# Moving sixteen projection chunks from the stick-breaking stage into the delta-rule stage of a hybrid decoder layer

**Profile.** One profiled execution on the slowest core, in us unless ns is written; L12 is line 12 of the kernel. 1 busy time (PEld: TensorE's weight loads), 2 busy tenths in 40 slices (PEclk: granted clock), 3 DMA queues, 4 the chain that ended last, 5 costly groups with the idle time before them and its releaser, 6 DMA issues. The chain is left out here.

```text
span 2429.4 us, 24673 instructions
## 1 busy us (share of the span) xinstructions
PE 2024.9 (83%) x9310; PEld 1250.2 (51%) x9310; DVE 581.8 (24%) x1035; ACT 518.8 (21%) x890; POOL 221.0 (9%) x203
## 2 busy tenths in 40 slices
PE   5999998999979898876999498777887777777774
PEld 4888885777757685765877233222222222222221
DVE  4212122233355574642221300000000000000000
ACT  4222222343333433333222111000000000000000
POOL 0000000000012232240000000000000000000000
PEclk8999999999989898988999599889999889999998
DMA  5343331333332021054531899999999999999993
GB/s 208 106 135 113 115 121 53 112 115 107 90 113 96 30 66 52 9 147 141 175 106 38 348 377 413 413 416 414 411 413 408 387 394 393 400 388 400 411 409 147
DMA packets 146139, 558.10 MB, mean 230 GB/s; under 512 B 22980, under 2 KB 47655, under 8 KB 93735
## 3 DMA queue, kind: packets, MB, share of 16 engines
q1 hardware_dynamic: 128342, 508.07, 53.7%
q0 software_dynamic: 17744, 49.32, 6.6%
HBM read 526.90 MB, written 63.96 MB: 243 GB/s over the span
## 5 line engine op out<-in xcount | busy, mean ns | idle before, releaser
L2033 PE MATMUL ps<-e_raw,x 128*64 128x512 f32 x2016 | 507.7, 656 | 172.3 <-DMA e_raw<-in_w 171.0
L2033 PEld LDWEIGHTS ps<-e_raw,x 128*64 128x64 f32 x2016 | 149.1, 150 | 517.8 <-issue 273.9
L2042 PE MATMUL ps<-e_raw,e_hT 128*64 128x512 f32 x1008 | 225.6, 597 | 23.5 <-DMA e_raw<-in_w 22.7
L432 PE MATMUL ps<-hT_hi,w_hi 128*128 128x512 f32 x512 | 200.6, 392 | 6.8 <-DVE w_lo L409 6.8
L433 PE MATMUL ps<-hT_lo,w_hi 128*128 128x512 f32 x512 | 200.4, 391 | 0.0
L434 PE MATMUL ps<-hT_hi,w_lo 128*128 128x512 f32 x512 | 200.2, 391 | 0.0
L179 PE MATMUL ps<-hT_hi,f_hi 128*128 128x512 f32 x384 | 158.6, 413 | 2.7 <-PEq L88 2.7
L1987 DVE SCALAR_TENSOR_TENSOR e_hid<-ps,e_mid_r,e_act 128x512 f32<-128x512 f32 x16 | 12.0, 751 | 602.8 <-PE ps L2033 602.8
L2042 PEld LDWEIGHTS ps<-e_raw,e_hT 128*64 128x64 f32 x1008 | 69.0, 137 | 168.9 <-issue 121.1
L180 PE MATMUL ps<-hT_lo,f_hi 128*128 128x512 f32 x384 | 153.1, 399 | 0.0
L181 PE MATMUL ps<-hT_hi,f_lo 128*128 128x512 f32 x384 | 153.0, 398 | 0.0
(11 more groups left out here) (325 smaller groups left out, 2431.4 us busy)
## 6 DMA issues: line engine op xcount, KB each, us to landing
e_raw<-in_w SPq DMA_DIRECT2D x378, 1024.0 KB, 19.5
w_raw<-in_w_in SPq DMA_DIRECT2D x32, 1024.0 KB, 5.1
f_raw<-in_w_in SPq DMA_DIRECT2D x48, 512.0 KB, 3.9
o_raw<-in_w_o SPq DMA_DIRECT2D x16, 1024.0 KB, 5.6
proj_scratch<-p_stage POOLq DMA_DIRECT2D x8, 1024.0 KB, 8.8
s_qkv<-proj_scratch SPq DMA_DIRECT2D x8, 768.0 KB, 6.0
proj_scratch<-f_stage SPq DMA_DIRECT2D x12, 512.0 KB, 4.8
d_raw<-proj_scratch SPq DMA_DIRECT2D x8, 768.0 KB, 7.5
```

The costliest lines, as they stand in the source:

```text
L432: nc.tensor.matmul(out, hi[:, ch % 2, k, w], hT_hi[:, kt, :], start=kt == 0, stop=False)
L2033: mm = nc.tensor.matmul(ps[HALF[u], bank, :], xT[:, k, HALF[u]], w[:, u, j * FE:(j + 1) * FE], start=k == 0, stop=k == KT - 1)
L2042: mm = nc.tensor.matmul(ps[HALF[u], YB + c, :], hT[:, k, HALF[u]], w[:, u, c * FE:(c + 1) * FE], start=k == 0, stop=k == KC - 1)
```

**Old kernel.**

- time, median of 3 runs: 2434.7 us (2432.59 to 2443.4)
- profiled execution: its own time / its span: 2431.04 us / 2429.4 us
- granted TensorE clock, mean over the span: 0.929
- PE / DVE / ACT busy over the span: 83% / 24% / 21%
- third stick pair, 560 to 632 us: PE busy, granted clock: 69.76 of 72.00 us, 0.98
- delta prologue, 697 to 746 us: PE busy, granted clock: 35.49 of 49.00 us, 0.79
- first delta pair, 746 to 848 us: PE busy, granted clock: 88.82 of 102.00 us, 0.93
- second delta pair, 848 to 950 us: PE busy, granted clock: 87.05 of 102.00 us, 0.90

**Computes.**

```python
def hybrid_mixer(h, w_in, q_norm_w, k_norm_w, conv_w, a_log, dt_bias, out_norm_w, w_o):
    proj = h @ w_in
    ...
    o_sb = stick_breaking_attention(sb_q, sb_k, sb_v)
    ...
    qkv = jax.nn.silu(causal_depthwise_conv(proj[..., OFF_GDN_QKV:OFF_GDN_Z], conv_w))
    gq = l2_normalize(heads(qkv[..., :GDN_WIDTH], GDN_HEADS))
    gk = l2_normalize(heads(qkv[..., GDN_WIDTH:2 * GDN_WIDTH], GDN_HEADS))
    gv = heads(qkv[..., 2 * GDN_WIDTH:], GDN_HEADS).astype(jnp.float32)
    gz = proj[..., OFF_GDN_Z:OFF_GDN_A].reshape(b_, s_, GDN_HEADS, GDN_HEAD_DIM)
    ...
    o_gdn = chunk_gated_delta_rule(gq, gk, gv, log_decay, beta)
    o_gdn = rms_norm(o_gdn, out_norm_w) * jax.nn.silu(gz.astype(jnp.float32))
    ...
    return jnp.concatenate([o_sb, o_gdn], axis=-1) @ w_o

def reference(x, norm1_w, w_in, ...):
    x = x + hybrid_mixer(rms_norm(x, norm1_w[l]), w_in[l], ...)
    x = x + hierarchical_moe(rms_norm(x, norm2_w[l]), w_group[l], ...)
```

**Modification.** The filler's 48 chunks stay 48. The stick stage takes 16 of them instead of 32: four a pair. The delta stage takes 32 instead of 16: eight in the prologue instead of four, and eight instead of four in each of the first three pairs; the last pair has none, as before. In a stick pair the chunks now stand one between the logits, one behind them, one behind all four cumulations, and one behind the transposes for the next pair. In a delta pair the first four stay where they were; the new four stand behind the first of the six inversion levels, behind the last level, behind the first `vnew` matmuls of the scan, and behind the scan ahead of the sum of squares of the output. The units are put in another order so that each pair's tiles are ready in time, and the load queue asks for a pair's z tiles later in the pair. (In the diff, hunk headers are shortened, and hunks that only rename an index are left out.)

```diff
@@ -132,10 +132,8 @@
         self.staged, self.stored = sem("f_staged"), sem("f_stored")
-        pairs = range(HEADS // 2)
-        self.units = [TILE_GV, TILE_GV + 2]
-        self.units += [kind + 2 * i for i in (2, 3) for kind in (TILE_GQ, TILE_GK, TILE_GV)]
-        self.units += [TILE_GZ + 2 * i for i in pairs]
+        self.units = [TILE_GV, TILE_GV + 2, TILE_GQ + 4, TILE_GK + 4, TILE_GV + 4, TILE_GZ, TILE_GZ + 2]
+        self.units += [TILE_GQ + 6, TILE_GK + 6, TILE_GV + 6, TILE_GZ + 4, TILE_GZ + 6]
         self.chunks = 4 * len(self.units)
@@ -513,15 +511,13 @@
             for i in range(PAIRS):
-                for c in range(8):
-                    fill.load(sp, io, i * 8 + c + F_RAW)
+                for c in range(4):
+                    fill.load(sp, io, i * 4 + c + F_RAW)
                     if c == 1 and i:
-                        fill.store(sp, io, i * 2 - 1)
-                    if c == 2 and i + 1 < PAIRS:
+                        fill.store(sp, io, i - 1)
+                    if c == 1 and i + 1 < PAIRS:
                         load_qkv(i + 1)
-                    if c == 5:
-                        fill.store(sp, io, i * 2)
-            fill.store(sp, io, PAIRS * 2 - 1)
+            fill.store(sp, io, PAIRS - 1)
 
...
@@ -571,21 +567,16 @@
                 log_part(i, 1)
-                fill.split_hi(nc, act, i * 2, 1, first)
+                fill.split_hi(nc, act, i, 1, first)
                 log_part(i, 2)
                 log_part(i, 3)
                 split(i, 2)
                 if more:
                     for u in range(2):
                         square(i + 1, u)
-                weights(i, 0)
-                weights(i, 1)
+                for n in range(NT):
+                    weights(i, n)
                 split(i, 3)
-                weights(i, 2)
-                split(i, 4)
-                fill.out(nc, act, ps, i * 2, first)
-                weights(i, 3)
-                split(i, 5)
                 if more:
@@ -594,9 +585,8 @@
                     nc.scalar.copy(m_hi[u][:], ps[:, 3 * u, :]).then_inc(mhi_done[u], 1)
-                for c in (6, 7, 8):
-                    split(i, c)
-                fill.out(nc, act, ps, i * 2 + 1)
+                split(i, 4)
+                fill.out(nc, act, ps, i, first)
 
...
@@ -657,14 +647,13 @@
                 softplus(i, 3)
-                for c in (2, 3, 4, 5):
+                for c in (2, 3):
                     split(i, c)
                 for u in range(2):
                     dve.wait_ge(mhi_done[u], i + 1)
                     nc.vector.tensor_tensor(m_lo[u][:], ps[:, 3 * u, :], m_hi[u][:].bitcast(F32),
                                             ALU.subtract).then_inc(mlo_done[u], 1)
-                for c in (6, 7, 8):
-                    split(i, c)
+                split(i, 4)
 
...
@@ -725,13 +714,9 @@
                 products(i, 1)
-                cumulate(i, 0)
-                cumulate(i, 1)
+                for n in range(NT):
+                    cumulate(i, n)
                 products(i, 2)
-                cumulate(i, 2)
-                products(i, 3)
-                cumulate(i, 3)
-                products(i, 4)
                 for u in range(2):
@@ -742,12 +727,10 @@
                     mm.then_inc(o_done[u], 1)
-                products(i, 5)
                 if more:
                     for u in range(2):
                         turn_v(i + 1, u)
-                products(i, 6)
-                products(i, 7)
+                products(i, 3)
 
...
@@ -820,7 +804,7 @@
         NLV = len(LV)
-        UNIT = len(fill.units) - PAIRS
+        UNIT = len(fill.units) - 2 * PAIRS
 
@@ -872,16 +856,23 @@
             sp.dma_start(dtb[:], io.dt_bias.broadcast_to([P, HEADS])).then_inc(par_in, 16)
-            for c in range(4):
+            for c in range(8):
                 fill.load(sp, io, UNIT * 4 + c + F_RAW)
-            fill.store(sp, io, UNIT)
+                if c == 5:
+                    fill.store(sp, io, UNIT)
+            fill.store(sp, io, UNIT + 1)
             for i in range(PAIRS):
+                unit = UNIT + 2 * (i + 1)
+                if i + 1 < PAIRS:
+                    load(i + 1)
+                    for c in range(6):
+                        fill.load(sp, io, unit * 4 + c + F_RAW)
+                    fill.store(sp, io, unit)
                 load_z(i)
                 if i + 1 < PAIRS:
-                    load(i + 1)
-                    for c in range(4):
-                        fill.load(sp, io, (UNIT + i + 1) * 4 + c + F_RAW)
-                    fill.store(sp, io, UNIT + i + 1)
+                    for c in (6, 7):
+                        fill.load(sp, io, unit * 4 + c + F_RAW)
+                    fill.store(sp, io, unit + 1)
                     store_mix(i)
...
@@ -996,13 +990,17 @@
             square(0, 1)
+            fill.split_hi(nc, act, UNIT + 1, 0)
             load_exp_and_ln(nc)
+            fill.out(nc, act, ps, UNIT)
+            fill.split_hi(nc, act, UNIT + 1, 1)
             for u in range(2):
                 for n in range(2):
                     ln_sums(0, u, n, 3 * u + 1 + n)
                 rsqrt_sums(0, u)
-            fill.split_hi(nc, act, UNIT + 1, 0)
-            fill.out(nc, act, ps, UNIT)
+            for c in (2, 3, 4):
+                fill.split_hi(nc, act, UNIT + 1 + c // 4, c)
+            fill.out(nc, act, ps, UNIT + 1)
 
@@ -1011,8 +1009,8 @@
                 if more:
-                    fill.split_hi(nc, act, i + (UNIT + 1), 1)
-                    fill.split_hi(nc, act, i + (UNIT + 1), 2)
+                    split(i, 1)
+                    split(i, 2)
                 for u in range(2):
@@ -1020,21 +1018,24 @@
                 if more:
-                    fill.split_hi(nc, act, i + (UNIT + 1), 3)
+                    split(i, 3)
                 for u in range(2):
                     head = i * 2 + u
                     act.wait_ge(m["vt_done"][u], i + 1)
                     for c in range(NT):
                         nc.scalar.activation(vb[u][:, c, :], chunks(ps[:, 3 * u, :])[:, c, :], ACT.Copy,
                                              scale=col(beta, head, c)).then_inc(m["vb_done"][u], 1)
-                if ahead:
-                    fill.split_hi(nc, act, i + (UNIT + 2), 0)
+                if more:
+                    split(i, 4)
                 for n, l in enumerate(LV):
                     for u in range(2):
                         act.wait_ge(m["P_mm"][u], i * NLV + (n + 1))
                         nc.scalar.copy(Pm[u][:], chunks(ps[:, 3 * u + 2, :])).then_inc(m["P_out"][u], 1)
                     if more and n == 0:
-                        fill.out(nc, act, ps, i + (UNIT + 1))
+                        fill.out(nc, act, ps, i * 2 + (UNIT + 2))
+                        split(i, 5)
+                    if more and n == 2:
+                        split(i, 6)
                     if more and n == 3:
@@ -1050,6 +1051,10 @@
                         nc.scalar.copy(vnew[u][:], ps[:, 3 * u, 0:P]).then_inc(m["vn_done"][u], 1)
+                    if more and c == 0:
+                        split(i, 7)
+                    if ahead and c == 1:
+                        split(i, 8)
                     if more and c % 2:
@@ -1058,6 +1063,8 @@
                     nc.scalar.activation(row(dt[u]), ps[:, 3 * u + 1, :], ACT.Square).then_inc(m["osq_done"][u], 1)
+                if more:
+                    fill.out(nc, act, ps, i * 2 + (UNIT + 3))
                 for u in range(2):
@@ -1133,8 +1140,11 @@
                 conv(0, *step)
-            fill.split_lo(nc, dve, UNIT, 3)
-            fill.split_lo(nc, dve, UNIT + 1, 0)
+            for c in range(3, 9):
+                fill.split_lo(nc, dve, UNIT + c // 4, c)
+
+            def split(i, c):
+                fill.split_lo(nc, dve, i * 2 + (UNIT + 2 + c // 4), c)
 
...
@@ -1195,8 +1207,10 @@
                         nc.vector.tensor_tensor(at_, at_, packed(ps[:, b + 2, :], l), ALU.subtract).then_inc(m["Y_out"][u], 1)
-                    if ahead and n == 0:
-                        fill.split_lo(nc, dve, i + (UNIT + 2), 0)
+                    if more and n == 0:
+                        split(i, 5)
+                    if more and n == 2:
+                        split(i, 6)
                     if more:
@@ -1240,14 +1258,15 @@
             def products(i, c):
-                fill.products(nc, pe, ps, i + (UNIT + 1), c)
+                fill.products(nc, pe, ps, i * 2 + (UNIT + 2 + c // 4), c)
 
             fill.products(nc, pe, ps, UNIT, 0)
             pe.wait_ge(gstep, 6)
             nc.tensor.matmul(ps[:, 0, 0:HEADS * NT], s.tri[:], g[:].rearrange("p h c -> p (h c)"), start=True, stop=True)
             nc.tensor.matmul(ps[:, 1, 0:HEADS * NT], s.ones[:], g[:].rearrange("p h c -> p (h c)"), start=True,
                              stop=True).then_inc(gmm, 1)
-            fill.products(nc, pe, ps, UNIT, 1)
+            for c in (1, 2, 3):
```

(27 more changed lines are left out.)

**Estimate beforehand.** The prediction took TensorE as the limit in the stick stage, with waits to fill in the delta stage. Its terms, -86 + 17 + 36 = -33 us, gave about 2401 us, range 2383 to 2423.

**After the run.** Run time went down by 2.2%.

The changed kernel takes 2381.1 us (2379.89 to 2384.92, 4 runs) against 2434.91 us before: a ratio of 0.9783, 95% interval 0.9768 to 0.9799. It is faster by 53.8 us; the forecast was 33 us, and its range ended at 2383 us. The trace after spans 2378.3 us, 51.1 us less than the trace before, with a mean granted clock of 0.940 instead of 0.929.

The account below looks back on a forecast made before the run.

Parts of the forecast that it names:

- Sixteen chunks leave the stick stage, worth 91 us: Stick stage: TensorE is busy nearly all of a pair's 72 us; sixteen chunks at 5.7 us leave, worth 91 us.
- 5 us given back for new gaps in the stick stage: Stick stage: four chunks left mostly cover the ScalarE and VectorE chain; 5 us lost to gaps and last stores, 86 saved.
- the stores of the last pair: Stick stage, last pair: fewer chunks now hide its stores; part of the estimated 5 us given back.
- The prologue pays 17 us, as one older chunk fills the 5.7 us wait ahead of the sums of squares: Delta prologue: four more chunks, 22.6 us; one older chunk moves into 5.7 us idle, so about 17 us cost.
- A delta pair pays 12 us, three 36 us, for four chunks each that fill waits and restore the clock: Delta pairs: 22.6 us of chunks less 8.3 waits, 3 clock, 1.5 convolutions, plus 2 splits: about 12 us each.
- the convolutions that VectorE catches up with: Delta pair: the chunk in the inversion levels lets VectorE finish its convolutions, about 1.5 us back.
- 3 us were forecast: Delta pair: clock is 0.50 after the waits; with gaps filled, some 3 us a pair come back.
- the 2 us that the prediction put on the added splits of VectorE and ScalarE: Delta pair: the added splits on VectorE and ScalarE cost about 2 us.
- Slower by a bare chain in the stick stage and chunks that fill nothing: Stick pairs wait 10 us each (40 back), delta chunks fill nothing (85 to pay): +34 us, 2469 us; chance of slower 0.05.

**Why the prediction was too cautious.**

The main cause of the measured 53.8 us is a move of equal work from where TensorE had no slack to where it waited, plus a load that moved with it. In the stick stage sixteen chunks left at 5.66 us each, 90.6 us; in the delta stage the same sixteen cost 47.3 us. On top of its chunks the stick stage lost another 8.1 us, because the load of q, k and v is issued earlier.

**Sixteen chunks leave the stick stage, worth 91 us: right.** TensorE was busy in 69.76 of a pair's 72 us before the change and in 45.50 and 45.98 of 46 us in two pairs after it.

**5 us given back for new gaps in the stick stage: wrong, and the step that failed.** The stage became 98.6 us shorter, not 86. The prediction took it that the waits on the other engines' chain would stay mostly covered by the chunks that remain, and had no term for the load that the diff moves. TensorE's wait ahead of the third cumulation, 2.2 to 2.7 us in each of the first three pairs, was not followed to what released it. That was a DMA: ScalarE stood 7.06 us for the next pair's q, k and v while this pair's weights stood behind in its order. The Trainium skill, page "TensorE: Matmul & The Clock Gate", section "Architectural detail: the array is 16× 32×32, not 1× 128×128", says that ScalarE and VectorE are strictly first in, first out; the trace agrees, as the weights start at 585.52 us, right behind the squares that waited. The change also issues that load one filler load earlier (`c == 1` instead of `c == 2` in the load queue). With this one line alone on the kernel before, and every chunk left in place, the kernel took 2421.83 us against 2432.78 us, 11 us faster, and TensorE's 7.6 us of waits there were gone. With the line put back in the changed kernel it took 2412.54 us, 31 us more than the changed kernel; those waits were 24.1 us, and slower matmuls behind them cost another 7.8 us. The stick stage was then 65.8 us shorter than before the change: of the 90.6 us of the chunks, 24.8 us were given back, where the forecast put 5 us. So the fear behind the 5 us was sound, and larger than it was priced: thinner filler does bare a chain. The earlier load kept it covered, and a diff line that looked like renumbering was worth 31 of the 53.8 us once the filler was thin. The other half of the 5 us, the stores of the last pair, was small: that pair became 22.3 us shorter with four chunks of 22.6 us fewer.

**The prologue pays 17 us, as one older chunk fills the 5.7 us wait ahead of the sums of squares: right, with two terms left out that cancel.** It grew by 16.2 us, and that wait is gone. Against it stands a new wait of 1.7 us for a split on VectorE. The eight sum-of-squares matmuls took 1.88 and 3.73 us before and 3.60 us after, 2.0 us less, at a granted clock of 1.00 in the window of 635 to 640 us instead of 0.72 in that of 721 to 733 us.

**A delta pair pays 12 us, three 36 us, for four chunks each that fill waits and restore the clock: the mechanism right, the size a little high.** The three grew by 9.7, 9.3 and 10.9 us, 29.9 us together. In the first pair, four chunks are 22.6 us. The waits for the last level, for `vnew` and for the squares of the output gave back 2.4, 3.1 and 2.9 us, as forecast. From the first inversion level to the last, the pair grew by 4.7 us with one chunk in it, so 1.0 us came back there; the forecast had 1.5 us, for the convolutions that VectorE catches up with, and no run shows that it was these. The clock gave back three amounts. The sum of squares and the matmuls up to the next pair ran at 2.4 GHz instead of 1.2 GHz: from 3.57 to 1.93 us, 1.6 us. Between the first `vnew` product and the sum of squares the pair grew by 1.4 us, with 5.7 us of chunk and 2.9 us of lost wait, so another 1.3 us came back there. And 0.4 us came back between the first `vnew` matmul and the first `vnew` product (3.89 us before with 3.1 us of wait, 6.02 us after with a chunk of 5.66 us), at a clock of 1.00 instead of 0.67. That adds up to 3.3 us, where 3 us were forecast, and these terms make 9.9 us of the pair's measured 9.7 us.

What was too dear was the 2 us that the prediction put on the added splits of VectorE and ScalarE. TensorE's wait for `d_res` did grow, from 2.4 to 3.9 us over three pairs, 0.5 us a pair that the 1.3 us already holds. But it was 3.9 us too with the four new chunks in one block, where VectorE's part of the scan holds none of their splits. It holds the split for the next pair's first chunk, which the change moved there from the inversion levels. Right behind that split the wait is 0.91 us; in the third pair, which does not have it, the waits are as before the change. So this cost belongs to a moved split. The wait for `d_kn` at the start of a pair grew too, from 4.6 to 6.4 us over three pairs, and the stretch from a pair's start to its first inversion level by 0.0, 0.3 and 0.4 us; whether the added splits or copies do that was not tested.

That the gaps paid for the chunks, and not the delta stage's mere share of idle time, another run showed. With the four new chunks of each pair in one block behind the fourth, ahead of the inversion levels, the kernel took 2418.27 us, 37 us more than the changed kernel. The first pair was 22.7 us longer than before the change, 1.2 us of it a wait of the block's own for ScalarE's copy-out. The waits came back as 8.8, 8.6 and 7.1 us over three pairs, and so did a clock of 0.50 behind the wait for `vnew`.

**Slower by a bare chain in the stick stage and chunks that fill nothing: did not happen.** Each half of it can be made, though: with the late load TensorE waits 24.1 us in the stick stage, and the block pays the full price in the delta pairs. Each alone still left the kernel faster than before, by 20 us and by 14.5 us; both together were not run.

The chunks' price by slot rests on landmarks of one trace each; the totals of the three variants rest on timed runs. The 11 and 31 us of the load hold in their two kernels, one with eight chunks a stick pair and one with four.

**What to carry to other kernels.**

Filler work is priced by its slot: the same four chunks cost the first delta pair 22.7 us in one block and 9.7 us spread into TensorE's waits, so list the waits of the stage that receives the work and put one piece into each. When filler leaves a stage, follow every wait there to what released it, across the in-order engine between: a wait that a chunk half hid (2.5 us) shows in full (8 us) once the chunk is gone, and the cure may be one load issued a place earlier. Here that load alone was worth 11 us with thick filler and 31 us with thin filler, so read the load queue's lines of a diff as changes in their own right.

**What the runs showed of the hardware.**

The granted clock does not answer alike to the same wait. With the four new chunks in one block, TensorE waited 2.93 us ahead of the sum of squares in each of the first three delta pairs, and the four matmuls behind it took 1.98, 2.56 and 3.78 us, at granted clocks of 1.00, 0.75 and 0.50. In the kernel before, the same wait was followed by 3.78 us each time.

```profile
778.90 1.98 PE L1381 MATMUL ps<-d_dt,ones 128*128 128x512 f32 x4 [2.93 <-ACT d_dt L1062]
902.40 2.56 PE L1381 MATMUL ps<-d_dt,ones 128*128 128x512 f32 x4 [2.93 <-ACT d_dt L1062]
1024.23 3.78 PE L1381 MATMUL ps<-d_dt,ones 128*128 128x512 f32 x4 [2.93 <-ACT d_dt L1062]
```

```profile
778.90:780.90 2.00, 1.98 (x4) 0.67 (x4) 0.00 (x0) 1.97 (x4) 0.00 (x0) 1.00 0.00 0
902.40:905.00 2.60, 2.60 (x5) 1.21 (x6) 0.00 (x0) 2.56 (x5) 0.00 (x0) 0.75 0.12 46
1024.20:1027.80 3.60, 3.57 (x4) 1.46 (x5) 0.07 (x1) 2.68 (x4) 0.00 (x0) 0.50 0.37 138
```

So what a filled wait gives back through the clock is no fixed sum: for these four matmuls it lies between nothing and 1.8 us. Why the three cases differ was not tested.
